# Longer fill runs between the chunks of a recurrent mixer, and a projection that ends tile by tile into half units

### What does this kernel compute?

```python
h = rms_norm(x, norm_mix_g[l])
proj = h @ w_in[l]
...
def step(state, inp):
    r_t, w_t, k_t, v_t, kk_t, a_t = inp
    sa = jnp.einsum('bhij,bhj->bhi', state, -kk_t)
    state = (state * w_t[:, :, None, :]
             + sa[..., None] * (kk_t * a_t)[:, :, None, :]
             + v_t[..., None] * k_t[:, :, None, :])
    y_t = jnp.einsum('bhij,bhj->bhi', state, r_t)
    return state, y_t
...
mixed = jax.nn.sigmoid(gate_a) * y_a + jax.nn.sigmoid(gate_b) * y_b
x = x + mixed @ w_o[l]
h = rms_norm(x, norm_ffn_g[l])
g_ff, u_ff = _split(h @ w_ffn_in[l], [FFN_HIDDEN, FFN_HIDDEN])
x = x + (jax.nn.silu(g_ff) * u_ff) @ w_ffn_out[l]
return rms_norm(x, norm_final_g)
```

### Which lines change?

In a chunk, fills are put together into eight runs; the 32-row products and merges go through the heads with the two halves in turn, in place of one half after the other, and wait for both halves at once. ScalarE copies a finished fill ahead of the token tiles. In the output projection the last three k-tiles go token tile by token tile; each tile is then added, normed, scaled by `gffn` (loaded in all partitions, no more folded into the split), transposed into its own two banks and split while the next tile is projected. The FFN's first three units are projected in halves of 256 tokens, the fourth tile's transposes between them.

```diff
@@ VectorE, end of the projection
+            def tile_norm(t):
+                mean_square(1, t)
+                norm(None, None, 1, t)
+                dve.scalar_tensor_tensor(out=xn2[:, t, :], in0=x2[:, t, :], scalar=rstd[:, 1, t:t + 1], in1=gffn[:],
+                                         op0=ALU.mult, op1=ALU.mult).then_inc(xn_ready, 1)
...
+            tile_add(0)
+            tile_norm(0)
+            tile_add(1)
+            tile_norm(1)
+            tile_add(2)
+            tile_lo(0)
+            tile_norm(2)
+            tile_lo(1)
+            tile_add(3)
+            split_lo(U_FI + 1, U_FI + 1)
+            tile_norm(3)
+            tile_lo(2)
             split_lo(U_FI + 2, U_FI + 2)
-            h_lo(1, "g_ffn")
+            tile_lo(3)
@@ TensorE, a chunk
-                fill(c, 0, 0, 2 if c else 6)
+                fill(c, 0, 0, 2 if c else 3)
...
-                    if c:
-                        fill(c, 0, 2 + q // 2, 1)
+                    if q == 2:
+                        fill(c, 0, *((2, 4) if c else (3, 3)))
...
+            def products_32(c):
...
                 for h in range(NH):
-                    ins = pe.matmul(PS[hi, 4 + half, QB * h:QB * h + QB], MT_rb[lo, h, 0, hi], Tc[lo, h % 4, h // 4, c, :],
-                                    start=True, stop=True, tile_position=(HD * half, HD * half + QB))
-                ins.then_inc(pr_mm, 1)
+                    for half in range(2):
+                        lo, hi = slice(HD * half, HD * half + QB), slice(HD * half + QB, HD * half + HD)
+                        ins = pe.matmul(PS[hi, 4 + half, QB * h:QB * h + QB], MT_rb[lo, h, 0, hi],
+                                        Tc[lo, h % 4, h // 4, c, :], start=True, stop=True,
+                                        tile_position=(HD * half, HD * half + QB))
+                        if h == NH - 1:
+                            ins.then_inc(pr_mm, 1)
...
-                fill(c, 1, 4, 1)
+                fill(c, 1, 5, 1)
...
                 scores(c)
+                fill(c, 0, 6, 2)
                 tokens(c)
-                fill(c, 0, 6, 2)
                 if c:
                     y_T(c - 1)
-                products_32(c, 0)
-                fill(c, 1, 0, 1)
-                products_32(c, 1)
-                fill(c, 1, 1, 1)
-                merge_32(c, 0)
-                merge_32(c, 1)
-                fill(c, 1, 2, 1)
+                products_32(c)
+                fill(c, 1, 0, 2)
+                merge_32(c)
+                fill(c, 1, 2, 2)
                 products_64(c, 0)
                 products_64(c, 1)
-                fill(c, 1, 3, 1)
+                fill(c, 1, 4, 1)
                 merge_64(c, 0)
                 merge_64(c, 1)
                 solve(c)
-                fill(c, 1, 5, 2)
+                fill(c, 1, 6, 2)
                 if more:
                     state(c)
-                fill(c, 1, 7, 1)
                 outputs(c)
@@ TensorE, end of the projection
+            def tile_T(t):
+                pe.wait_ge(xn_ready, TT + t + 1)
+                for k in range(KD):
+                    ins = pe.transpose(PS[:, 2 * t + k // 4, k % 4 * P:(k % 4 + 1) * P], xn2[:, t, k * P:(k + 1) * P],
+                                       ident[:])
+                ins.then_inc(xT_ready, 1)
+
+            for t in range(TT):
+                for k in range(KD - LAST, KD):
+                    take(U_WO + k)
+                    pe.wait_ge(mixlo_ready, k + 1)
+                    ins = by_rows(k, t)
+                    if t == TT - 1:
+                        ins.then_inc(w_used, 1)
+                if t < TT - 1:
+                    ins.then_inc(wo_mm, 1)
+                if t:
+                    tile_T(t - 1)
+
+            def half_unit(n, cols_):
+                u = U_FI + n
+                q = u % NSPL
+                for k in range(KD):
+                    w = slice(k * P, (k + 1) * P)
+                    ins = three(PS[:, n, cols_], w_hi[:, q, w], w_lo[:, q, w], hT_hi[:, k, cols_], hT_lo[:, k, cols_],
+                                k == 0 and cols_.start == 0, k == KD - 1 and cols_.start > 0)
+                return ins
+
+            first, second = slice(0, T // 2), slice(T // 2, T)
+            pe.wait_ge(hlo_ready, KD + 2)
+            for n in range(3):
+                if n == 2:
+                    tile_T(TT - 1)
+                take(U_FI + n)
+                half_unit(n, first)
+            pe.wait_ge(hlo_ready, KD + 4)
+            for n in range(3):
+                half_unit(n, second).then_inc(w_used, 1)
+            take(U_FI + 3)
+            project(U_FI + 3, U_FI + 3, 3).then_inc(w_used, 1)
```

More of the change, by code:

```diff
@@ L93 @@
 for _n, _k in (("mu", 12), ("mu_wa", 1), ("mu_g", 2), ("w0", 4), ("a0", 4), ("k_k", 4), ("k_a", 4),
-               ("r_k", 4), ("ln_w", 4), ("ln_b", 4), ("g_mix", 8), ("g_ffn", 8)):
+               ("r_k", 4), ("ln_w", 4), ("ln_b", 4), ("g_mix", 8)):
     PC[_n] = (_at, _k)
@@ L281, in build @@
         junk2 = sb("junk2", [P, D])
+        gffn = sb("gffn", [P, D])
         at[0] = base
@@ L439, in build @@
                       (k_k[0], "k_k", P), (k_a[0], "k_a", P), (r_k[0].rearrange("h d -> (h d)"), "r_k", P),
-                      (ln_x_w[0], "ln_w", P), (ln_x_b[0], "ln_b", P), (norm_mix_g[0], "g_mix", P),
-                      (norm_ffn_g[0], "g_ffn", P))
+                      (ln_x_w[0], "ln_w", P), (ln_x_b[0], "ln_b", P), (norm_mix_g[0], "g_mix", P))
         def load_param(queue, row, loaded):
@@ L574, in _ @@
                         sp.dma_start(x2[:, t, :], xd[:, t, :]).then_inc(x_again, 16)
+                    sp.dma_start(gffn[:], norm_ffn_g[0].partition_broadcast(P)).then_inc(x_again, 16)
             with sp.Fori(0, FT // 2) as i:
@@ L980, in _ @@
                 split_hi(U_QK + 2 * c + LEAD, U_QK + 2 * c + LEAD)
+                fill_out(2 * c)
                 tokens(c)
-                fill_out(2 * c)
                 if c:
@@ L1053, in _, with tile_hi @@
             mix_hi(KD - 1)
-            for k in range(KD - 1):
+            for k in range(KD - 2):
                 split_hi(U_WO + k + LEAD, U_WO + k + LEAD)
             act.activation(warm[:, 2:3], warm[:, 0:1], ACT.Sqrt)
-            for n, t in enumerate(WO_ORDER):
-                squares(x2, junk2, 1, n, (x2_ready, n + 1), t)
-                std(TT + n)
+            def tile_norm(t):
+                squares(x2, junk2, 1, t, (x2_ready, t + 1))
+                std(TT + t)
+            def tile_hi(t):
+                act.wait_ge(xT_ready, KD + t + 1)
+                act.activation(hT_hi[:, :, t * P:(t + 1) * P].rearrange("p (a b) c -> p a b c", a=2),
+                               PS[:, 2 * t:2 * t + 2, :].rearrange("p a (b c) -> p a b c", c=P), ACT.Copy)\
+                   .then_inc(hhi_ready, 1)
+            tile_norm(0)
+            tile_norm(1)
+            tile_hi(0)
+            tile_norm(2)
+            tile_hi(1)
+            split_hi(U_FI + 1, U_FI + 1)
+            tile_hi(2)
+            tile_norm(3)
             split_hi(U_FI + 2, U_FI + 2)
-            h_hi(1, "g_ffn")
+            tile_hi(3)
             with act.Fori(0, FT // 2) as i:
@@ L1415, in _, with tile_add @@
             mix_lo(KD - 1)
-            for k in range(KD - 1):
+            for k in range(KD - 2):
                 split_lo(U_WO + k + LEAD, U_WO + k + LEAD)
             dve.memset(ss[:, 0, 0:1], 0.0).then_inc(prod_ready, 2)
[L1422 to L1425, removed]
+            dve.wait_ge(x_again, 16 * (TT + 1))
+            def tile_add(t):
+                if t < TT - 1:
+                    dve.wait_ge(wo_mm, t + 1)
                 else:
@@ L1430, in _, with tile_norm, tile_lo @@
                                   ALU.add).then_inc(x2_ready, 1)
[L1431 to L1435, removed]
+            def tile_norm(t):
+                mean_square(1, t)
+                norm(None, None, 1, t)
+                dve.scalar_tensor_tensor(out=xn2[:, t, :], in0=x2[:, t, :], scalar=rstd[:, 1, t:t + 1], in1=gffn[:],
+                                         op0=ALU.mult, op1=ALU.mult).then_inc(xn_ready, 1)
+            def tile_lo(t):
+                dve.wait_ge(hhi_ready, KD + t + 1)
+                dve.tensor_tensor(hT_lo[:, :, t * P:(t + 1) * P].rearrange("p (a b) c -> p a b c", a=2),
+                                  PS[:, 2 * t:2 * t + 2, :].rearrange("p a (b c) -> p a b c", c=P),
+                                  hT_hi[:, :, t * P:(t + 1) * P].bitcast(F32).rearrange("p (a b) c -> p a b c", a=2),
+                                  ALU.subtract).then_inc(hlo_ready, 1)
+            tile_add(0)
+            tile_norm(0)
+            tile_add(1)
+            tile_norm(1)
+            tile_add(2)
+            tile_lo(0)
+            tile_norm(2)
+            tile_lo(1)
+            tile_add(3)
+            split_lo(U_FI + 1, U_FI + 1)
+            tile_norm(3)
+            tile_lo(2)
             split_lo(U_FI + 2, U_FI + 2)
-            h_lo(1, "g_ffn")
```

(64 more changed lines are left out.)

### What did one profiled run look like?

How to read it: one execution, slowest core, us unless ns; L and a number is a source line. 1 busy time by engine, 2 the same in 40 slices (tenths; PEclk the granted TensorE clock), 3 DMA queues, 4 the chain that set the end, 5 groups by cost and what they waited for, 6 DMA issues and landing times.

```text
span 874.8 us, 12042 instructions
## 1 busy us (share of the span) xinstructions
PE 845.1 (97%) x4561; PEld 672.9 (77%) x4561; DVE 411.1 (47%) x600; ACT 334.1 (38%) x512; POOL 117.2 (13%) x124
## 2 busy tenths in 40 slices
PE   4999999999999999999999899999999999999996
PEld 4677767778778777777888688888888888888885
DVE  5479768442442544554662464444444444322214
ACT  6568342222314544335431364444444444211122
POOL 3053860221322211000330000000000000000000
PEclk9999999999999999999999999999999999999999
DMA  6421341411113322222334223333333332222222
GB/s 189 134 73 48 78 142 48 108 50 37 37 37 121 108 62 73 73 69 76 97 137 166 59 84 99 97 97 99 97 97 98 96 96 96 97 96 97 97 73 96
DMA packets 122299, 79.45 MB, mean 91 GB/s; under 512 B 15034, under 2 KB 110323, under 8 KB 122259
## 3 DMA queue, kind: packets, MB, share of 16 engines
q1 hardware_dynamic: 122066, 78.87, 30.2%
q0 software_dynamic: 192, 0.02, 0.0%
HBM read 73.63 MB, written 5.24 MB: 90 GB/s over the span
## 4 chain that ended last, share of the span: by engine, by line
PE 89%; DVE 6%; ACT 3%; DMA 1%; issue 1%; POOL 0%; SPq 0%; ACTq 0%; DVEq 0%
PE PS L1487 25%; PE PS L1489 24%; PE PS L1488 24%; PE PS L1839 1%; PE PS L1850 1%; PE PS L1862 1%; PE PS L1583 1%; DVE sq L1179 1%; DVE w_lo L1105 1%; PE PS L1517 1%; PE PS L1688 1%; PE PS L1728 1%; PE PS L1706 1%; PE PS L1727 1%; DMA xt<-in_x_dram 1%; PE PS L1766 1%
## 5 line engine op out<-in xcount | busy, mean ns | idle before, releaser
L1487 PE MATMUL PS<-hT_hi,w_hi 128*128 128x512 f32 (+1 forms) x664 | 268.5, 404 | 4.8 <-DVE hT_lo L1129 2.8
L1489 PE MATMUL PS<-hT_hi,w_lo 128*128 128x512 f32 (+1 forms) x664 | 259.5, 391 | 0.0
L1488 PE MATMUL PS<-hT_lo,w_hi 128*128 128x512 f32 (+1 forms) x664 | 259.2, 390 | 0.0
L1105 DVE TENSOR_TENSOR w_lo<-wraw,w_hi 128x1024 fp32r<-128x1024 f32 (+1 forms) x125 | 164.5, 1317 | 156.8 <-ACT w_hi L766 154.5
L766 ACT ACTIVATE w_hi<-wraw 128x1024 fp32r<-128x1024 f32 (+1 forms) x125 | 131.1, 1050 | 132.9 <-PE PS L1489 111.5
L1487 PEld LDWEIGHTS PS<-hT_hi,w_hi 128*128 128x128 f32 (+1 forms) x664 | 124.3, 187 | 40.5 <-issue 12.6
L1489 PEld LDWEIGHTS PS<-hT_hi,w_lo 128*128 128x128 f32 (+1 forms) x664 | 124.3, 187 | 27.4
L1488 PEld LDWEIGHTS PS<-hT_lo,w_hi 128*128 128x128 f32 (+1 forms) x664 | 124.6, 188 | 25.1 <-issue 1.0
L1487 PE MATMUL PS<-w_hi,act_hi 128*128 128x512 f32 x176 | 68.5, 389 | 0.0
L1488 PE MATMUL PS<-w_lo,act_hi 128*128 128x512 f32 x176 | 68.5, 389 | 0.0
L1489 PE MATMUL PS<-w_hi,act_lo 128*128 128x512 f32 x176 | 68.5, 389 | 0.0
(11 more groups left out here) (237 smaller groups left out, 1039.1 us busy)
## 6 DMA issues: line engine op xcount, KB each, us to landing
wraw<-in_w_ffn_in_dram SPq DMA_DIRECT2D x88, 256.0 KB, 3.0
wraw<-in_w_in_dram SPq DMA_DIRECT2D x82, 256.0 KB, 3.1
wraw<-in_w_ffn_out_dram SPq DMA_DIRECT2D x44, 256.0 KB, 2.9
wraw<-in_w_o_dram SPq DMA_DIRECT2D x16, 256.0 KB, 3.1
xt<-in_x_dram SPq DMA_DIRECT2D x4, 512.0 KB, 5.5
qk_scratch<-stage SPq DMA_DIRECT2D x8, 256.0 KB, 2.8
qkT<-qk_scratch SPq DMA_DIRECT2D x4, 512.0 KB, 4.6
wraw<-in_w_up_a_dram SPq DMA_DIRECT2D x8, 256.0 KB, 2.9
```

Of the source, the lines that this page charges most:

```text
L1105: dve.tensor_tensor(w_lo[:, q, 0:n], wraw[:, s, 0:n], w_hi[:, q, 0:n].bitcast(F32), ALU.subtract)\
L1487: pe.matmul(out_, a_hi, b_hi, start=start, stop=False)
L1488: pe.matmul(out_, a_hi, b_lo, start=False, stop=False)
L1489: return pe.matmul(out_, a_lo, b_hi, start=False, stop=stop)
```

### How long did it take before?

| | |
|---|---|
| time, median of 3 runs | 874.7 us (874.69 to 876.67) |
| the profiled execution's own time | 876.54 us |
| its span | 874.8 us |
| TensorE matmul (PE) busy | 845.1 us, 97% |
| weight loads (PEld) busy | 672.9 us, 77% |
| VectorE (DVE) busy | 411.1 us, 47% |
| ScalarE (ACT) busy | 334.1 us, 38% |
| granted TensorE clock | 0.994 |

### Faster or slower?

Change in run time: -1.8%.

The changed kernel takes 860.2 us (857.97 to 860.79, 4 runs) against 875.4 us (874.69 to 876.67) before: 15.2 us less, ratio 0.9823, 95% interval 0.9803 to 0.9843. The prediction was 867 us, 7.8 us less than the 874.7 us of the first three runs before.

The account below looks back on a forecast made before the run. TensorE was taken to bound the kernel at both places of the change; 5.3 us in the chunks and about 2.5 us at the projection's end made 7.8 us, so 867.0 us, within 862.5 to 872.0.

Parts of the forecast that it names:

- fewer runs of fills: Chunks: each run of fills costs about 0.20 us beyond its work; 16 fewer runs in four chunks give 3.2 us.
- 32-row halves in turn: Chunks: if alternating corners overlap, products lose about 0.6 and merges about 0.3 us a chunk, 3.6 us in four.
- waits of TensorE: Chunks: longer fill runs leave fewer places to hide VectorE's and ScalarE's answers; 1.5 us given back.
- 3.8 from the waits: Projection's end: tile-by-tile work covers each tile's norm; of 4.3 us TensorE idle, 0.5 remains.
- switches: Projection's end: three or four more switches between transposes and projection cost 0.2 us each, 0.8 us.
- half units: Projection's end: 144 matmuls of 256 columns replace 72 of 512, the same 16.6 us; perhaps 0.5 us taken back.
- The prediction's way to a slower kernel: Half units: each half matmul waits 187 ns for a weight load, 10.3 us more; about 879 us; slower given 0.06.

### Why was the prediction wrong?

The prediction had the direction and the places right (faster, through TensorE's path in the chunks and at the projection's end) and about half the size: it gave 7.8 us, 5.3 in the chunks and 2.5 at the projection's end; the median fell by 15.2 us, and the traces show 10.1 and 4.9.

**The main cause is the chunk stage, and in it the fill runs that are gone: 5.4 of its 10.1 us.** The stage fell from 144.3 to 134.2 us, and the chunk part alone took the kernel to 865.75 us against 874.82 (ratio 0.9892, 0.9863 to 0.9921). TensorE is busy there nearly all the time, so whatever leaves its queue leaves the span. The forecast counted 16 runs fewer; the traces show 47 and 32, since two of the old ones stand together in the last chunk. Added up over the stretches between one kind of matmul and the next in both traces, the 10.1 us are:

| | forecast | in the traces |
|---|---|---|
| fewer runs of fills (forecast 16, in the traces 15), at the fills' own ends | 3.2 | 3.2 |
| small products that a fill no longer cuts in two | none | 2.2 |
| 32-row halves in turn | 3.6 | 3.1 |
| waits of TensorE | -1.5 | 1.6 |

Undone one at a time in the changed kernel, the cuts of the scores, the halves in turn and the place of the first chunk's fills cost the stage 2.8, 2.8 and 0.5 us. That is 6.1 of the 10.1 us; the rest is read from the two traces and was not run by itself.

- *The waits failed the most.* I gave back 1.5 us because fewer places for fills would leave VectorE's and ScalarE's answers uncovered. The other way round, TensorE's idle time in the stage fell from 3.0 to 1.4 us. What counted here was not the number of places, but whether fills stand where TensorE waits: before, all six pieces of the first chunk's first run stood ahead of the scores and none between them, and the third pair of scores waited 0.72 us for VectorE's copies. With those six put back in front the wait was 0.71 us again and the stage 0.5 us longer. The same wait in the third and fourth chunks (0.27 and 0.26 us) went too, behind a run of four pieces in place of one, and so did 0.79 us ahead of the first chunk's token transposes, where a fill now stands; 0.21 and 0.25 us came new elsewhere. These are read from the two timelines alone. Forecast and outcome differ by 3.1 us in this term.
- *A run was priced at half.* I read 0.20 us from its first matmul (0.43 us, the next 0.23). A run beside 32- or 64-row products does cost that, but where it cuts a group in two, the group pays about as much again: two groups of eight score matmuls take 2.13 us, one of sixteen 1.93. With eight such cuts put back the stage grew by 2.8 us with 0.3 us less idle, 0.39 us a cut. Between products of 128 rows a run of one piece took 0.78 to 0.82 us, 0.1 over its work. Not priced: 2.2 us.
- *The halves in turn were about right*, 3.6 us forecast. One after the other, products took 1.02 us (with no fill between them) and merges 1.03; in turn both take 0.62 to 0.63. That is 3.1 to 3.2 us in four chunks, and 2.8 us on the stage when it was undone. I had taken 0.62 us for each half of the products, but 0.2 of it was the price of the cut. The Trainium skill, "TensorE: Matmul & The Clock Gate", "Part 3: Packing small matmuls — row/col tiling", says that matmuls at different positions of the array run concurrently; the trace agrees, 0.62 us for 32 records against 1.02.

**At the projection's end the clock was left out.** I forecast 2.5 us: 3.8 from the waits, less 0.8 for switches and 0.5 for half units. The waits gave 3.9 (4.33 to 0.43 us idle). But the 32 transposes behind the old wait, which I took as fixed work of 5.4 us, also fell, from 5.38 to 3.23 us, which is 2.15 us that the sum did not have. Behind 3.44 us of idle the granted clock stood at 0.50 (1.2 GHz) from 502.3 to 505.3 us, with 6 or 7 transposes a microsecond. With 15 useless matmuls put in place of that wait in the kernel before it stayed at 1.00 and 10 or 11 were passed; that stage got 1.6 us shorter though nothing was removed. The sign was in the records: a transpose took 352 ns in the median there, and 272 at the fastest. The page's 40 slices, all at 9, are too wide to show it.

The Trainium skill, "TensorE: Matmul & The Clock Gate", "Why this matters for your kernels", warns of idle gaps between bursts because the clock falls behind them; this case agrees, with 5.4 against 3.2 us for the same transposes.

The half units cost more than forecast, 1.05 us in place of 0.5: 144 matmuls in 17.4 us (489.62 to 507.84 less 0.79 for the transposes between them), 0.121 us each, against 16.4 us for 72 whole ones. The prediction's way to a slower kernel, that each half matmul waits for a weight load of 187 ns (26.9 us in all), did not come; but from 490 to 496 us the weight loads were busy for all of the 6 us, so they may set this pace; no run here separates that. Switches behind the transposes cost 0.08 us each, not 0.2; of the three more, two lie within the 17.4 us. In sum 3.9 + 2.15 - 1.05 - 0.08 = 4.9 us, as measured from the start of the output projection to that of the FFN's second product.

**Left open:** the profiles differ by a further 1.3 us ahead of the chunks. In the one before the first projection ran at a granted clock of 0.53 from 19 to 21 us, in the one after at 1.00. Three traces with the old beginning show about half the clock there, and of four with the new beginning one does (0.55 from 16 to 19 us). The wait just ahead of that projection does not decide it by its length: it was 1.87 us in the kernel before, and the same 1.87 us in the changed kernel with its scores cut by fills again, where the clock stayed at 1.00. The bonus products start at 139.6 to 140.5 us with the old beginning and at 137.1 to 139.2 with the new one, which no more loads `g_ffn` there; so a part may be the change's, and no run separates it.

### What carries over to other kernels?

Where one engine is busy throughout, price a switch between two kinds of work at both sides, the run that is put in and the group that it cuts, by comparing groups of 8 and 16 of the same matmul in the profile. Place covering work by where the engine waits, and not by how many gaps there are. When a wait on TensorE like the 3.44 us here goes, look at the granted clock of the work behind it in stretches of a microsecond; that work may be waiting to become shorter too.

### What was not expected of the hardware?

- The price of a switch hangs on the array shape of the neighbours: a fill of three 512-column matmuls took 0.89 to 0.91 us between 64-row products, and 0.78 to 0.82 us between 128-row products; the next matmul started 0.32 us behind the fill's last one in the first case and 0.24 in the second.
- Behind the 3.44 us of idle the granted clock stayed at 0.93 to 0.98 in the first microsecond and fell to 0.50 only then, for some three microseconds, with TensorE already busy again. In the kernel before it was back at 1.00 from 505.6 us on, and since 501.36 TensorE had passed nothing but transposes.
- A matmul with half the columns (256 in place of 512) took 0.121 us, 6% over half of 0.2275.
